# A hybrid diffusion backbone on one core: the residual x through DRAM, and three short stages in another order

### What does this kernel compute?

```python
shift, scale, gate = modulation(c, w_mod[l], b_mod[l])      # SiLU(c) @ w_mod + b_mod
h = rms_norm(xs, norm_w[l]) * (1.0 + scale) + shift
proj = einsum('btd,de->bte', h, w_in)                       # 1024 x 9008
#   -> q, k, v, gate of a gated DeltaNet, of attention, of a Mamba-2 scan
o_a = gdn_scan(...)          # two directions, chunked
o_b = attention(rope(rms_norm(q)), rope(rms_norm(k)), v)
y = rms_norm((y_f + rev(y_b) + d * x) * silu(z_c))          # of the Mamba-2 scan
merged = sigmoid(g_a) * branch_a + sigmoid(g_b) * branch_b + sigmoid(g_c) * branch_c
xs = xs + gate * (merged @ w_out)                           # the residual x
```

### Which lines change?

x no longer stays in SBUF between stages. At the start ScalarE copies the turned tiles into two buffers x_blk, from which GpSimd stores them to x_d; all five engines now wait in the first barrier. Every layer begins by loading x_sb from x_d. In stage 13 DVE adds in place in `wide`, and GpSimd stores that block to x_d. At the end, tiles are loaded from x_d into x_blk. SP keeps to barrier 0, and DVE splits both first groups behind it. In stage 3 SP issues the u_raw loads ahead of ain, and DVE and GpSimd take their steps in another order; in stage 7 `y_total` follows one tile after `y_turn` instead of two. The waits in ScalarE's and DVE's stage 1 that protected the old stores are gone.

```diff
@@ -357,4 +357,5 @@
 
-        a = fresh(EV)
+        a = fresh(WT)
         x_tok = [place(a, f"x_tok{n}", [P, D_MODEL]) for n in range(2)]
+        x_blk = [place(a, f"x_blk{n}", [P, KT, P]) for n in range(2)]
         f_gain = place(a, "f_gain", [P, D_MODEL])
@@ -706,3 +707,3 @@
                 sp.dma_start(x_tok[t % 2][:], src).then_inc(tok_in[t % 2], 16)
-            sp.drain().then_inc(phase_done, 1)
+            first_barrier(sp)
 
@@ -710,2 +711,4 @@
 
+                for k in range(KT):
+                    sp.dma_start(x_sb[:, k], x_d[k]).then_inc(x_in_sb, 16)
                 wm = A["w_mod"][l].rearrange("(k p) n -> p k n", p=P)
@@ -715,4 +718,3 @@
                     sp.dma_start(w_mod[g % 3][:], wm[:, :, g * 2 * GW:(g + 1) * 2 * GW]).then_inc(mod_in[g % 3], 16)
-                sp.wait_ge(mod_used, l * 6 + 4)
-                arrive(sp, l, 0)
+                barrier(sp, l, 0)
 
@@ -762,6 +764,2 @@
 
-                def ain_load(t, p):
-                    sp.dma_start(ain[p][:], proj_d[B_ATT:B_ATT + 6, :, cols(t)].rearrange("k p t -> p k t")).then_inc(tile_in[p], 16)
-                ain_load(0, 0)
-                ain_load(1, 1)
                 for d in range(2):
@@ -770,2 +768,6 @@
 
+                def ain_load(t, p):
+                    sp.dma_start(ain[p][:], proj_d[B_ATT:B_ATT + 6, :, cols(t)].rearrange("k p t -> p k t")).then_inc(tile_in[p], 16)
+                ain_load(0, 0)
+                ain_load(1, 1)
                 with sp.Fori(0, 3) as i:
@@ -929,6 +931,12 @@
             sp.dma_start(f_gain[:], A["final_norm_w"].partition_broadcast(P)).then_inc(cst_in, 16)
-            for t in range(NT):
-                sp.wait_ge(x_new, t + 1)
-                dst = O["y_sample"].rearrange("b t d -> (b t) d")[t * P:(t + 1) * P] if t < NS else O["y_prompt"].rearrange("b t d -> (b t) d")
-                sp.dma_start(dst, x_tok[t % 2][:]).then_inc(f_out[t % 2], 16)
+            for t in range(NT + 2):
+                if t < NT:
+                    if t >= 2:
+                        sp.wait_ge(tok_turned, NT + t - 1)
+                    sp.dma_start(x_blk[t % 2][:], x_d[:, :, cols(t)].rearrange("k p t -> p k t")).then_inc(tok_in[t % 2], 16)
+                if t >= 2:
+                    sp.wait_ge(x_new, DEPTH * KT + t - 1)
+                    u = t - 2
+                    dst = O["y_sample"].rearrange("b t d -> (b t) d")[u * P:(u + 1) * P] if u < NS else O["y_prompt"].rearrange("b t d -> (b t) d")
+                    sp.dma_start(dst, x_tok[u % 2][:]).then_inc(f_out[u % 2], 16)
             sp.wait_ge(f_out[0], 80)
@@ -1247,5 +1255,4 @@
                     y_turn(t)
-                    if t >= 2:
-                        y_total(t - 2)
-                y_total(NT - 2)
+                    if t:
+                        y_total(t - 1)
                 y_total(NT - 1)
@@ -1388,6 +1395,7 @@
             for t in range(NT):
+                pe.wait_ge(tok_in[t % 2], 16 * ((5 - t % 2) + t // 2 + 1))
                 if t >= 2:
-                    pe.wait_ge(x_new, t - 1)
+                    pe.wait_ge(x_new, DEPTH * KT + t - 1)
                 for k in range(KT):
-                    last = pe.transpose(bank(2 * (t % 2), P, k * P), x_sb[:, k, cols(t)], ident)
+                    last = pe.transpose(bank(2 * (t % 2), P, k * P), x_blk[t % 2][:, k], ident)
                 last.then_inc(tok_turned, 1)
@@ -1401,3 +1409,5 @@
                 act.wait_ge(tok_turned, t + 1)
-                act.activation(x_sb[:, :, cols(t)], PSUM[:, 1024 * (t % 2):1024 * (t % 2) + 1024].rearrange("p (k t) -> p k t", t=P), ACT.Copy).then_inc(first_c, 1)
+                if t >= 2:
+                    act.wait_ge(x_out[t % 2], 16 * (t // 2))
+                act.activation(x_blk[t % 2][:], PSUM[:, 1024 * (t % 2):1024 * (t % 2) + 1024].rearrange("p (k t) -> p k t", t=P), ACT.Copy).then_inc(first_c, 1)
             first_barrier(act)
@@ -1419,2 +1429,3 @@
                         act.dma_start(qk_gain[:, at + h], A[name][l].partition_broadcast(P)).then_inc(vec_loaded, 16)
+                act.wait_ge(x_in_sb, l * 160 + 128)
                 for k in range(KT):
@@ -1447,5 +1458,2 @@
                 barrier(act, l, 0)
-                for b in range(2):
-                    act.wait_ge(x_out[b], l * 64 + 64)
-                    act.sem_inc(waits_held, 1)
 
@@ -1549,3 +1557,3 @@
                     else:
-                        act.wait_ge(x_in_sb, l * 32 + 32)
+                        act.wait_ge(x_in_sb, l * 160 + 160)
                         src = ain[1][:, 0].rearrange("p (g d) -> p g d", d=AD)
@@ -1728,3 +1736,3 @@
                 if t >= 2:
-                    act.wait_ge(x_new, t - 1)
+                    act.wait_ge(x_new, DEPTH * KT + t - 1)
                 if t:
@@ -1745,2 +1753,8 @@
             pool.tensor_copy(far_r[:], cst[:, C_NEG:C_NEG + 2])
+            for t in range(NT):
+                pool.wait_ge(first_c, t + 1)
+                pool.sem_inc(waits_held, 1)
+                pool.dma_start(x_d[:, :, cols(t)].rearrange("k p t -> p k t"), x_blk[t % 2][:]).then_inc(x_out[t % 2], 16)
+            pool.wait_ge(x_out[0], 80)
+            pool.wait_ge(x_out[1], 64)
             first_barrier(pool)
@@ -1751,6 +1765,2 @@
                 pool.tensor_tensor(r_tok[:], stat[:, 0:NT], minus_half[:, 0:NT], ALU.pow).then_inc(n_r, 1)
-                pool.wait_ge(mod_used, l * 6 + 6)
-                pool.sem_inc(waits_held, 1)
-                for k in range(KT):
-                    pool.dma_start(x_d[k], x_sb[:, k]).then_inc(x_out[k % 2], 16)
                 barrier(pool, l, 0)
@@ -1832,5 +1842,5 @@
                 for t in range(NT):
+                    sine_part(t)
                     if t + 1 < NT:
                         inverse_rms(t + 1)
-                    sine_part(t)
                 barrier(pool, l, 3)
@@ -1911,2 +1921,9 @@
 
+                for blk in range(KT):
+                    b = blk % 2
+                    pool.wait_ge(x_new, l * KT + blk + 1)
+                    pool.sem_inc(waits_held, 1)
+                    pool.dma_start(x_d[blk], wide[b][:]).then_inc(x_out[b], 16)
+                    pool.wait_ge(x_out[b], 16 * (5 - b) + l * 64 + 16 * (blk // 2) + 16)
+                    pool.sem_inc(wide_free[b], 1)
                 barrier(pool, l, 13)
@@ -1980,4 +1997,2 @@
                 dve.tensor_scalar(coef[:], coef[:], -1.0, None, ALU.mult)
-                dve.wait_ge(mod_used, l * 6 + 6)
-                split_group(dve, l, 0, 0, 0, KT)
                 barrier(dve, l, 0)
@@ -1985,6 +2000,2 @@
 
-                split_group(dve, l, 1, 1, 0, KT)
-                for b in range(2):
-                    dve.wait_ge(x_out[b], l * 64 + 64)
-                    dve.sem_inc(waits_held, 1)
                 for b in range(2):
@@ -1992,3 +2003,4 @@
                         dve.memset(conv_in[b][:, c:c + 1], 0.0)
-                dve.drain()
+                split_group(dve, l, 0, 0, 0, KT)
+                split_group(dve, l, 1, 1, 0, KT)
                 D = {k: v[:] for k, v in dec.items()}
@@ -2169,6 +2181,6 @@
                         rotate(t - 1)
-                    if t + 1 < NT:
-                        head_sums(t + 1)
                     if t < NT:
                         scale_heads(t)
+                    if t + 1 < NT:
+                        head_sums(t + 1)
                     if t:
@@ -2380,7 +2392,7 @@
                 def merge_out(blk, b):
-                    w, x = thirds(wide[b][:]), thirds(x_sb[:, blk])
-                    dve.scalar_tensor_tensor(x[:, 0:2], acc(b)[:, 0:2], half_gate[:, blk, 0:1], w[:, 0:2], ALU.mult, ALU.add)
+                    w = thirds(wide[b][:])
+                    dve.scalar_tensor_tensor(w[:, 0:2], acc(b)[:, 0:2], half_gate[:, blk, 0:1], w[:, 0:2], ALU.mult, ALU.add)
                     for c, (lo, hi) in enumerate(((0, THIRD - PROMPT), (THIRD - PROMPT, THIRD))):
-                        last = dve.scalar_tensor_tensor(x[:, 2, lo:hi], acc(b)[:, 2, lo:hi], half_gate[:, blk, c:c + 1], w[:, 2, lo:hi], ALU.mult, ALU.add)
-                    last.then_inc(wide_free[b], 1)
+                        last = dve.scalar_tensor_tensor(w[:, 2, lo:hi], acc(b)[:, 2, lo:hi], half_gate[:, blk, c:c + 1], w[:, 2, lo:hi], ALU.mult, ALU.add)
+                    last.then_inc(x_new, 1)
                     dve.drain().then_inc(acc_free[b], 1)
```

More of the change, by code:

```diff
@@ L760, in _ @@
                 barrier(sp, l, 2)
+                for d in range(2):
+                    sp.dma_start(u_raw[:, d], adiag_d[d]).then_inc(beta_in, 16)
+                    sp.dma_start(u_raw[32 * d:32 * d + 16, 2], adiag_p_d[d]).then_inc(beta_in, 16)
                 def ain_load(t, p):
@@ L766, in _ @@
                 ain_load(1, 1)
-                for d in range(2):
-                    sp.dma_start(u_raw[:, d], adiag_d[d]).then_inc(beta_in, 16)
-                    sp.dma_start(u_raw[32 * d:32 * d + 16, 2], adiag_p_d[d]).then_inc(beta_in, 16)
                 with sp.Fori(0, 3) as i:
```

(4 more changed lines are left out.)

### What does the profiler show before the change?

The page is one execution under the profiler, slowest core; times in us unless marked ns, Lnnn a source line. Parts: engine busy times, 40 slices in busy tenths (PEclk is TensorE's granted clock), DMA queues, the critical chain, the costliest instruction groups (busy, mean ns, idle before and its releaser), DMA issues.

```text
span 4866.0 us, 63992 instructions
## 1 busy us (share of the span) xinstructions
PE 4137.8 (85%) x24849; PEld 3865.4 (79%) x24849; DVE 2168.9 (45%) x2548; ACT 1038.9 (21%) x1855; POOL 591.0 (12%) x725
## 2 busy tenths in 40 slices
PE   5999999974997868777969999999659978678698
PEld 2999999973887838777939999999549866478688
DVE  3532541126665683235345225311366657723463
ACT  2110111013344510221021112010234353102200
POOL 0010000034100140000000100000340002300000
PEclk7999999986998989888989999999869989789799
DMA  5222222234001441443252222222520035334332
GB/s 212 91 85 83 78 92 91 83 117 160 12 18 63 161 158 57 149 151 105 84 184 90 90 70 87 92 91 74 185 84 14 16 96 172 122 107 141 118 120 91
DMA packets 421562, 497.62 MB, mean 102 GB/s; under 512 B 77602, under 2 KB 357508, under 8 KB 413772
## 3 DMA queue, kind: packets, MB, share of 16 engines
q1 hardware_dynamic: 354840, 384.79, 24.4%
q0 software_dynamic: 33856, 94.70, 5.2%
q10 hardware_dynamic: 32636, 15.04, 1.1%
HBM read 325.08 MB, written 169.37 MB: 102 GB/s over the span
## 4 chain that ended last, share of the span: by engine, by line
PE 69%; DVE 7%; DMA 6%; issue 6%; SPq 4%; DVEq 3%; POOL 2%; ACT 1%; ACTq 1%; POOLq 0%
PE PSUM L677 14%; PE PSUM L679 14%; PE PSUM L678 14%; PE PSUM L1114 5%; PE PSUM L1261 4%; PE PSUM L1135 3%; PE PSUM L1103 2%; PE PSUM L1104 2%; SPq L898 2%; PE PSUM L1364 1%; PE PSUM L1365 1%; PE PSUM L1366 1%; DMA g_XY<-xy_d 1%; DMA xin<-proj_d 1%; PE PSUM L1167 1%
## 5 line engine op out<-in xcount | busy, mean ns | idle before, releaser
L677 PE MATMUL PSUM<-h_hi,w_hi 128*128 128x384 f32 x3456 | 1160.3, 336 | 38.3 <-DVEq L523 30.1
L678 PE MATMUL PSUM<-h_lo,w_hi 128*128 128x384 f32 x3456 | 1158.5, 335 | 0.0
L679 PE MATMUL PSUM<-h_hi,w_lo 128*128 128x384 f32 x3456 | 1158.3, 335 | 0.0
L677 PEld LDWEIGHTS PSUM<-h_hi,w_hi 128*128 128x128 f32 x3456 | 651.9, 189 | 39.3 <-issue 30.2
L678 PEld LDWEIGHTS PSUM<-h_lo,w_hi 128*128 128x128 f32 x3456 | 652.1, 189 | 0.0
L679 PEld LDWEIGHTS PSUM<-h_hi,w_lo 128*128 128x128 f32 x3456 | 651.8, 189 | 0.0
L661 DVE CAST w_hi<-w_raw 128x2048 fp32r<-128x2048 f32 (+1 forms) x104 | 118.9, 1143 | 719.7 <-PE PSUM L679 584.1
L677 PE MATMUL PSUM<-b_hi,w_hi 128*128 128x384 f32 x768 | 263.7, 343 | 28.3 <-DVE w_lo L663 10.8
L1114 PE MATMUL PSUM<-v_all,prob_t 128*128 128x64 f32 x2336 | 283.9, 276 | 2.3 <-DVE prob_t L2246 2.2
L1767 POOL DMA_DIRECT2D proj_d<-leave x140 | 80.9, 578 | 1684.5 <-ACT leave L1490 650.7
L1114 PEld LDWEIGHTS PSUM<-v_all,prob_t 128*128 128x128 f32 x2336 | 279.4, 196 | 4.6 <-issue 3.5
(11 more groups left out here) (310 smaller groups left out, 6615.8 us busy)
## 6 DMA issues: line engine op xcount, KB each, us to landing
w_raw<-in_w_in SPq DMA_DIRECT2D x70, 1024.0 KB, 5.0
proj_d<-leave POOLq DMA_DIRECT2D x140, 512.0 KB, 2.9
g_t<-gdn_tile_d SPq DMA_DIRECT2D x36, 1024.0 KB, 8.2
gdn_tile_d<-g_out SPq DMA_DIRECT2D x18, 1792.0 KB, 7.5
wide<-proj_d SPq DMA_DIRECT2D x48, 576.0 KB, 3.8
w_mod<-in_w_mod SPq DMA_DIRECT2D x12, 2048.0 KB, 16.9
xs<-ssm_tok_d SPq DMA_DIRECT2D x36, 640.0 KB, 4.9
ssm_tok_d<-x_rest SPq DMA_DIRECT2D x36, 512.0 KB, 3.2
```

Of the source, the lines that this page charges most:

```text
L677: pe.matmul(dst, wh, x_hi[:, k, lo:hi], start=(k == 0), stop=False)
L678: pe.matmul(dst, wh, x_lo[:, k, lo:hi], start=False, stop=False)
L679: last = pe.matmul(dst, wl, x_hi[:, k, lo:hi], start=False, stop=(k == kt - 1))
```

### How long did it take before?

| | |
|---|---|
| Median of 3 runs | 4865.1 us (4842.11 to 4867.67) |
| The profiled execution | 4867.67 us, its span 4866.0 us |
| TensorE busy | 4137.8 us, 85% of the span |
| VectorE, ScalarE, GpSimd busy | 45%, 21%, 12% |
| Moved by DMA | 497.62 MB, 102 GB/s on average |

### Faster or slower?

New time over old: 1.0178, so slower.

The changed kernel takes 4936.32 us (median of 4, 4928.15 to 4956.53) against 4856.39 us for the kernel before, run beside it (4842.11 to 4867.67): a difference of 80 us. The ratio on record is 1.0178, 95% interval 1.0153 to 1.0203; more executions stand behind it than behind these medians (21 of the changed kernel, 4927.05 to 4959.73, median 4939.04). By it the change costs 74 to 99 us, some 86. The forecast was 4939 us, +74. The total fits better than its parts do: two of them were too small, one had the wrong sign, and the rest of the kernel differed by 24 us between the two profiled runs.

A forecast was written before the change was run, and what follows sets the result against it. The prediction took a chain of waits, 69% TensorE, to bound the kernel, so only lateness there or where it waits counts. Its terms sum to +74.4 us: 4939 us on the median of 4865.1, range 4906 to 4968.

The forecast's parts named there:

- Step 1: Opening of layer 0: x's store and reload, with small loads slowing w_mod, delay the first product of x_sb, +18.1 us.
- rival B: Opening of layer 0: GpSimd's store issue grows with pieces to 4.4 us, barrier at 54 not 42; 4951 us, chance 0.13.
- Rival A: Layer openings: small loads drain while x_sb loads, so first product 10.1 us sooner per layer; 4919 us, chance 0.18.
- Step 4: Before the heads' stage: u_raw loads issued ahead of ain lengthen TensorE's wait, +2.3 us per layer.
- Step 5: Heads' stage: new DVE and GpSimd order shortens the tile period from 6.81 to 6.1-6.5 us, -6 us in all.
- the 6.1 that the prediction called strict: Heads' stage: tile period in us if the skill's rule on DVE and GpSimd excluding one another is taken strictly.
- Step 6: The y stage: DVE's gate waits for TensorE's turn, +1.44 us in six rounds per layer, +17.3 us.
- Steps 2 and 3: First projection weights load after barrier 0, +5.1 per layer; layer's last store, +3.7 twice; layer 1's opening, +12.6 us.
- Step 7: The end: x reloaded from x_d, first tile +4.6 us, then 3.24 us per tile not 2.54, +5.6; together +10.2.
- Rival C: Whole kernel: all new transfers are hidden, leaving 11 us; 4876 us, within 0.5% of no change, chance 0.04.

The follow-up runs named there:

- the last two kernels above: Changed kernel, all steps mended but x's way through x_d: 4870.53 us; kernel before, two qk_gain loads and the heads' order of 6.10 us a tile: 4816.8 us.

### Why was the prediction right, and where it was not?

Measured in the two profiled runs, in the order of the prediction's terms:

| step | predicted | measured |
|---|---|---|
| 1. opening of layer 0 | +18.1 | 109.87 - 92.99 = +16.9 |
| 2. first weights, two layers | +10.2 | 34.55, 34.72 against 29.69, 29.67: +9.9 |
| 3. block store at layer's end, twice | +7.4 | merge to SP's next load: +4.5 and +4.3, +8.8 |
| 3. opening of layer 1 | +12.6 | 68.5 - 56.2 = +12.3 |
| 4. u_raw ahead of ain, twice | +4.6 | +4.1 and +2.8: +6.9 |
| 5. heads' order, both layers | -6 | +1.4 twice: +2.9 |
| 6. y stage | +17.3 | +8.7 and +9.0: +17.7 |
| 7. end | +10.2 | +6.1 (first tile) and +7.5: +13.6 |
| sum | +74.4 | +89.0 |

The spans differ by 65.0 us, so 24 us came back outside these steps, 11.9 of them in the first attention stage, where the clock was higher. The seven other stores of a layer show no cost: from the last total of the y stage to the last merge it took 610.5 and 602.1 us, against 608.0 and 606.6 before. Against the interval of the ratio (+74 to +99) the forecast lies at the lower edge and was some 12 us low; the 89.0 of the steps lies within. That 4939 stands so close to the measured 4936 is luck in part: it was added up from a base of 4865.1, the median of three runs, and the kernel before took 4856.39 when it ran beside the changed one, 8.7 us less.

**Step 1** was right in its mechanism and nearly in size. The barrier is at 42.3 as predicted (copies 3.2 us apart in the mean where I had 3.3, the last one over at 37.3). GpSimd's issue takes 0.89 us with 1024 pieces (1.08 for the first) against 0.53 with 128, so rival B's 4.4 is out. The Trainium skill, DMA: Bandwidth & Descriptors, section Anatomy of one DMA, says that many descriptors can be emitted before their cost shows; here 896 more do show, but only as 0.36 us. Two parts erred against each other. The first w_mod matmul came 29.1 us after SP's start, not 27: q10's other small loads had slowed x_sb, whose last packet started 15.5 us after SP's first load where the sum had it landed at 14. And 38.5 us passed from there to the first product, not 41.8. Of these 3.3 us, 1.5 are the second group, late by 0.83 and not 2.3. The 39.5 taken from layer 1 of the kernel before had the wait for qk_gain taken off, but not what came with it: the third group took 9.69 us there, behind 7.31 us of waiting, and 7.03 here. Against that the first two groups took 16.8 us here and 15.6 there. The sum had qk_gain's loads begin 16 us after SP. ScalarE issues them from 48.97, 6.6 us after SP, but by the trace's packet records the first packet of 256 B starts at 57.6, 15.3 us after SP, as x_sb's last ones pass (57.8); in layer 1 it is 15.5 us. So w_mod, and not x_sb, was their partner, as the sum had it. Rival A, at 58.7 us for the opening, was out: it took 67.5 and 68.5.

**Step 4** was mis-sized: I took 2.3, between the issue (2.0) and the transfer (2.9), as if one hid the other. They add. SP issues ain 1.8 us later, and its landing takes 5.8 us to TensorE's start instead of 3.5, behind u_raw's bytes. The run with ain first gives it all back. In layer 1, +2.8 was low: the other runs of the changed order wait 21.3 to 23.2 us there.

**Step 5** failed. It said that the loop would become sine part, power and two products, 6.1 to 6.5 us. That loop does close: 2.28 + 0.33 + 2.36 + 1.84 = 6.81. But I had added durations without hand-offs (0.33 us until the sums came, which stand behind a qk_c of 1.54; 0.2 in the 1.84) and with a power of 1.95. The stall was not removed but moved onto qk_c, the next DVE product with two inputs in SBUF beside the sine part. In the changed order qk_c stands between DVE's gain product and the sums, so the sine part, released by the gain product, runs beside qk_c first and not beside the sums; the 6.1 that the prediction called strict left qk_c out. The run with the sums ahead of qk_c shows it: 6.10. The wrong sign comes from the last tile, 1.04 us a layer as shown above; the other 0.4 us of the +1.4 stayed with the old order.

**Step 6** was right to 0.4 us, also in the count of tiles that pay. **Steps 2 and 3** held; the store at the layer's end costs 4.4 where I had 3.7. **Step 7** was low for both of its parts: x_blk's first load took 6.1 us to TensorE's start where I used z_c's landing of 3.9, and the median landing of its loads, in one queue with the stores, is 4.9, so three tiles take 10.4 us and not 9.7.

Rival C (all of it hidden) is excluded: each term showed in its stage. The y stage, u_raw and the first weights gave their microseconds back when undone, the end 5.1 of its 7.5 per-tile ones. The way through x_d was not undone by itself; it is what lies between the last two kernels above.

### What carries over to other kernels?

A fixed order in which one engine waits for a result of the same round turns two parallel engines into one; count what stands queued behind the waiting instruction. Where a slow queue of small packets runs beside a queue of large ones, count packets and not bytes, and thin out the small loads before moving the large ones: that alone made the kernel before 0.58% faster, and 0.78% with an order in which DVE's reduction, not its products, runs beside GpSimd (the two intervals overlap; the order's part is read from its stage). In layer 0 of that kernel the gain came another way: ScalarE's own squares stood behind its issues. An engine that sends many small loads may be held by them ahead of its work. And with a scatter of 10 us in an untouched stage, judge a small edit by its own stage.

### What did the runs show of the hardware?

- Two queues of hardware DMA shared the engines one packet for one: 1053 against 1051 in 16 us, though one had packets of 2 KB and the other mostly of 256 B.
- Beside a GpSimd product from SBUF, a DVE product with two SBUF inputs took 1.54 us instead of 0.82, a tensor_scalar of 10 columns 0.74 instead of 0.17, and a reduction the same 0.82; GpSimd's two instructions took 2.65, 2.28 and 1.69 us, depending on what DVE ran beside them.
- In the steady tiles of the heads' stage the power of ten columns on GpSimd took 1.95 us in one order and 2.36 to 2.46 in the others.
- The same 2204 matmuls of attention were busy 297.93 us at a granted clock of 0.93 and 287.24 at 0.97, run to run.
